# Attention of the first two layers: values held still, probabilities moving, outputs by feature

### What is the reference?

```python
for l in range(DEPTH):
    h = rmsnorm(x, norm_g[l])
    c = split_columns(h @ w_in[l])
    y_a = flat(dilated_window_attention(heads(c["a_q"]), heads(c["a_k"]), heads(c["a_v"]), slopes_a))
    y_a = y_a * jax.nn.silu(c["a_gate"])
    y_b = flat(mla_attention(c["b_cq"], c["b_ckv"], c["b_kpe"], ...)) * jax.nn.silu(c["b_gate"])
    g_c = jax.nn.sigmoid(c["c_g"]).reshape(B, S, N_HEADS, 3)
    # nsa: three softmax attentions (compressed, selected, window) over the same queries
    #   gates[..., 0:1] * o_cmp + gates[..., 1:2] * o_slc + gates[..., 2:3] * o_win
    y_c = flat(nsa_attention(..., g_c, ...)) * jax.nn.silu(c["c_gate"])
    y_d = flat(stick_breaking_attention(heads(c["d_q"]), heads(c["d_k"]), heads(c["d_v"])))
    y_d = y_d * jax.nn.silu(c["d_gate"])
    merged = 0.0
    for i, y in enumerate((y_a, y_b, y_c, y_d)):
        gate = jax.nn.sigmoid(h @ w_merge[l, i] + b_merge[l, i])
        merged = merged + gate * (y @ w_branch[l, i])
    x = x + merged @ w_out[l]
```

### What does the change do?

The probabilities are divided by their sum (and in branch `c` multiplied by the gate of their way) before they are turned. The turned probabilities then move through TensorE against values that stay as weights, so that results come out by feature; two heads of a pair go to the two halves of the columns. The gates are projected by feature too (`gate_T`, and 128 columns at a time for branch `a`), the gated result is written straight into `f.yT`, and `finish_branch` is gone. The projection of `b gate` moves from behind `values` of branch `a` to ahead of its `turned`.

```diff
+    def head(p, h):
+        return p[64 * (h % 2):64 * (h % 2) + 64, S * (h // 2):S * (h // 2) + S]
 ...
-                t.wait_ge(*act(f"{T} exp{i}"))
+                t.wait_ge(*dve(f"{T} pn{i}"))
                 tr(...)
         def values():
+            p = tile(f"{T} pv", (dve, f"{T} o"))
             for i in (1, 0):
-                p = tile(f"{T} pv{i}", (dve, f"{T} o{i}"))
                 t.wait_ge(*act(f"{T} pt{i}"))
-                mm([(p[:, u * 64:(u + 1) * 64], m.PTb[i][:, (u * (i + 1) + s) * P:(u * (i + 1) + s + 1) * P], vals(h, s), s == 0, s == i)
-                    for u, h in enumerate(HORD) for s in range(i + 1)], f"{T} pv{i}")
+            mm([(head(p, h)[:, s * P:S], vals(h, s), m.PT[s][:, HORD.index(h), :], s == 0, s == 1)
+                for k in range(2) for s in range(2) for h in (2 * k, 2 * k + 1)], f"{T} pv")
 ...
-        def finish_branch(b):
-            p = tile(L + f"yT{b}", (act, L + f"yT{b} out"))
-            t.wait_ge(*dve(L + f"y{b}"))
-            tr([(p[:, k * 256 + i * P:k * 256 + i * P + P], f.y[:, i, k * P:(k + 1) * P], idn)
-                for k in range(2) for i in range(NT)], L + f"yT{b}")
+        def gate_T(name, wn, kw, c0):
+            p = tile(L + name, (dve, L + name))
+            t.wait_ge(*m.w.landed(L + wn))
+            mm(proj_T(wcols(m.w(L + wn), KT, kw), hT, KT, [(p[:, 512 * n:512 * n + 256], slice(c0 + n * P, c0 + n * P + P)) for n in range(2)]),
+               L + name)
 ...
-        lv = proj_tok(hT, wcols(m.w(L + "in1"), KT, 512), KT, [pv[:, 512 * i:512 * i + 512] for i in range(NT)], slice(0, 512))
+        def a_v(i, ks):
+            mm([(pv[:, 512 * i:512 * i + 256], hT[:, k, i * P:(i + 1) * P], wv[:, k, 0:256], k == 0, k == KT - 1) for k in ks],
+               L + f"a v{i}" if ks[-1] == KT - 1 else None)
+        def a_gate(i, n, ks):
+            mm([(pv[:, 256 + 512 * n + i * P:256 + 512 * n + i * P + P], wv[:, k, 256 + n * P:256 + n * P + P], hT[:, k, i * P:(i + 1) * P],
+                 k == 0, k == KT - 1) for k in ks], L + f"a gate{i}{n}" if ks[-1] == KT - 1 else None)
 ...
         scores()
         fill(1)
+        gate_T("b gate", "in3", 512, 0)
         turned()
         fill(1)
         values()
-        tok_major("b gate", "in3", 256, 512, 0, (dve, L + "b gate"))
-        finish_branch(0)
         p = tile(L + "b cT", (dve, L + "b cT"))
         t.wait_ge(*dve(L + "b cq normed"))
 ...
+    # VectorE
+    def normed(n, T, SL, guard, gated=None):
+        ri = sums(n, T, guard)
+        if gated is not None:
+            tt(ri.rearrange("p (a j) -> p a j", a=2), ri.rearrange("p (a j) -> p a j", a=2), gated, MUL)
+        p4 = m.Pb[int(n)][:, 0:4 * SL].rearrange("p (u n) -> p u n", u=4)
+        tt(p4, p4, bc(ri.unsqueeze(2), [P, 4, SL]), MUL, f"{T} pn{n}")
 ...
         def outputs():
-            for i in (1, 0):
-                d4 = dst(i).rearrange("p (j a) n -> p a j n", j=2)
-                v.wait_ge(*pe(f"{T} pv{i}"))
-                tt(d4, ps(f"{T} pv{i}")[:, 0:256].rearrange("p (a j n) -> p a j n", a=2, j=2),
-                   bc(ri[i].rearrange("p (a j) -> p a j", a=2).unsqueeze(3), [P, 2, 2, 64]), MUL, f"{T} o{i}")
+            v.wait_ge(*pe(f"{T} pv"))
+            into(ps(f"{T} pv")[:, 0:512].rearrange("p (k s) -> p k s", k=2), f"{T} o")
 ...
+        def gated_into(b):
+            return lambda o, name: (tt(f.yT[b], o, gate[b], MUL, name), dve.name(L + f"y{b}"))
 ...
         summed()
+        gate_of("b gate", 1)
         fill()
         outputs()
-        tt(y, y, gate, MUL, L + "y0")
```

More of the change, by code:

```diff
@@ L327, in memory @@
     m.tfirst = arena[:, 0:at[0]]
-    m.Sb, m.Pb, m.PTb = ([carve(512), carve(1024)] for _ in range(3))
+    m.Sb, m.Pb = ([carve(512), carve(1024)] for _ in range(2))
+    m.PT = [carve(1024).rearrange("p (u n) -> p u n", u=4), carve(512).rearrange("p (u n) -> p u n", u=4)]
+    m.PTn = flat(m.PT[0])[:, 0:S]
     f = m.first = Memory()
-    f.gate, f.y = (carve(512).rearrange("p (t n) -> p t n", t=NT) for _ in range(2))
+    f.gate = [carve(512).rearrange("p (k s) -> p k s", k=2) for _ in range(2)]
     f.yT = [carve(512).rearrange("p (k s) -> p k s", k=2) for _ in range(4)]
@@ L355, in memory @@
     f.kcd, f.vcb = carve(32), carve(256)
-    at[0] = b0 + 512
-    f.ob = carve(512).rearrange("p (t n) -> p t n", t=NT)
     f.sp, f.lg = [m.Sb[1], m.Sb[0]], [m.Pb[1], m.Pb[0]]
@@ L588, in merge @@
                 t.wait_ge(*m.w.landed(wn))
-                t.wait_ge(*act(L + f"yT{b} out"))
+                t.wait_ge(*dve(L + f"y{b}"))
                 mm(proj_T(w, f.yT[b], 2, [(p[:, n * 256:(n + 1) * 256], slice((4 * half + n) * P, (4 * half + n + 1) * P))
@@ L601, in first_layer @@
         pv = tile(L + "a v", (dve, L + "a gate"))
-        lv = proj_tok(hT, wcols(m.w(L + "in1"), KT, 512), KT, [pv[:, 512 * i:512 * i + 512] for i in range(NT)], slice(0, 512))
+        wv = wcols(m.w(L + "in1"), KT, 512)
+        def a_v(i, ks):
[4 more added lines that the diff above has]
+                 k == 0, k == KT - 1) for k in ks], L + f"a gate{i}{n}" if ks[-1] == KT - 1 else None)
         h_ready(0)
@@ L605, in first_layer @@
             t.wait_ge(m.half_landed, 16)
-            mm(lv[:4])
+            a_v(0, range(4))
+            a_gate(0, 1, range(4))
         t.wait_ge(*m.w.landed(L + "in1"))
-        mm(lv[4 if l == 0 else 0:KT], L + "a v0")
+        a_v(0, range(4 if l == 0 else 0, KT))
+        a_gate(0, 1, range(4 if l == 0 else 0, KT))
+        a_gate(0, 0, range(KT))
         norm_in(l, 1)
@@ L614, in first_layer @@
         h_ready(1)
-        mm(lv[KT:], L + "a v")
+        a_v(1, range(KT))
+        for n in range(2):
+            a_gate(1, n, range(KT))
+        pe.name(L + "a v")
         mm(lc[KT:], L + "b c")
@@ L687, in first_layer @@
         fill(1)
-        finish_branch(1)
         ps.held.discard(ps.of[L + "c cmp"])
@@ L708, in first_layer @@
             p = tile(L + f"n tr{i}", (act, L + f"n pt{i}"))
-            t.wait_ge(*act(L + f"n exp{i}"))
+            t.wait_ge(*dve(L + f"n pn{i}"))
             tr([(p[:, 0:P], m.Pb[i][:, 0:P], idn)], L + f"n tr{i}")
@@ L713, in first_layer @@
         scores()
+        p = tile(L + "n pv", (dve, L + "n o"))
         for i in (1, 0):
-            p = tile(L + f"n pv{i}", (dve, L + f"n o{i}"))
             t.wait_ge(*act(L + f"n pt{i}"))
-            mm([(p[:, 0:256], m.PTb[i][:, 0:P], f.vcb, True, True)], L + f"n pv{i}")
+        mm([(p[:, S * k:S * k + S], f.vcb[:, k * P:k * P + P], m.PTn, True, True) for k in range(2)], L + "n pv")
         heads_T("d k", "in6", 512, 0, 1, (act, L + "d kT"))
@@ L727, in first_layer @@
                  qT[64 * hh:64 * hh + 64, j, s * P:S], True, True) for j in range(2) for hh in range(2)], L + f"d z{s}")
-        tok_major("c gate", "in5", 256, 512, 0, (dve, L + "c gate"))
-        tok_major("d gate", "in7", 256, 256, 0, (dve, L + "d gate"))
+        gate_T("c gate", "in5", 512, 0)
+        gate_T("d gate", "in7", 256, 0)
         fill(1)
-        finish_branch(2)
         p = tile(L + "d sum0", (dve, L + "d s0"))
@@ L746, in first_layer @@
         t.wait_ge(*dve(L + "d v"))
[L747 to L754, removed]
+        mm([(head(p, h)[:, s * P:S], v[:, s, h * 64:(h + 1) * 64], f.lg[s].rearrange("p (u n) -> p u n", u=4)[:, HORD.index(h), :],
+             s == 0, s == 1) for k in range(2) for s in range(2) for h in (2 * k, 2 * k + 1)], L + "d pv")
         fill(2)
-        finish_branch(3)
         merge(1)
@@ L1577, in sums, with attn @@
         return sm
-    def attn(T, was, scale, bias, dst):
-        ri = {}
+    def normed(n, T, SL, guard, gated=None):
[4 more added lines that the diff above has]
+        tt(p4, p4, bc(ri.unsqueeze(2), [P, 4, SL]), MUL, f"{T} pn{n}")
+    def attn(T, was, scale, bias, into):
         def scored():
@@ L1587, in scored, with summed @@
                 scores(str(i), T, ps(f"{T} score{i}"), m.Sb[i], P * (i + 1), scale, bias(i), False)
-        def summed():
+        def summed(gated=None):
             for i in (1, 0):
-                ri[i] = sums(str(i), T, False)
+                normed(str(i), T, P * (i + 1), False, gated and gated(i))
         def outputs():
-            for i in (1, 0):
-                d4 = dst(i).rearrange("p (j a) n -> p a j n", j=2)
-                v.wait_ge(*pe(f"{T} pv{i}"))
-                tt(d4, ps(f"{T} pv{i}")[:, 0:256].rearrange("p (a j n) -> p a j n", a=2, j=2),
-                   bc(ri[i].rearrange("p (a j) -> p a j", a=2).unsqueeze(3), [P, 2, 2, 64]), MUL, f"{T} o{i}")
+            v.wait_ge(*pe(f"{T} pv"))
+            into(ps(f"{T} pv")[:, 0:512].rearrange("p (k s) -> p k s", k=2), f"{T} o")
         return scored, summed, outputs
@@ L1603, in first_layer, with gate_of @@
         f, L = m.first, f"l{l} "
-        y, gate, tmp = f.y, f.gate, f.tmp
-        def gate_of(n, t0=0):
+        gate, tmp = f.gate, f.tmp
+        def gate_of(n, b, t0=0):
             v.wait_ge(*act(L + n + " sigmoid"))
```

(63 more changed lines are left out.)

### What did one profiled run look like?

One profiled execution on the slowest core, in us unless ns is written; L12 is line 12 of the kernel. 1 busy time (PEld: TensorE's weight loads), 2 busy tenths in 40 slices (PEclk: granted clock), 3 DMA queues, 4 the chain that ended last, 5 costly groups with the idle time before them and its releaser, 6 DMA issues.

```text
span 1993.6 us, 30675 instructions
## 1 busy us (share of the span) xinstructions
PE 1651.8 (83%) x13266; PEld 1046.2 (52%) x13266; DVE 654.3 (33%) x1153; ACT 371.0 (19%) x739; POOL 190.7 (10%) x91
## 2 busy tenths in 40 slices
PE   9999999999999997766566897999887767766664
PEld 6998976998986754222122332767854223221211
DVE  1355431355431464111111123573365212111103
ACT  1344211444201341000000011331211000000001
POOL 2231322231320000000000000000300000000000
PEclk9999999999999997988998898999997989888887
DMA  9342444342444456999999997222155999999994
GB/s 376 106 161 102 153 156 169 100 166 86 165 194 184 173 211 254 426 427 426 427 426 428 425 395 284 85 85 77 56 234 220 426 429 424 426 429 425 429 426 187
DMA packets 48230, 537.14 MB, mean 269 GB/s; under 512 B 4532, under 2 KB 12980, under 8 KB 15032
## 3 DMA queue, kind: packets, MB, share of 16 engines
q1 hardware_dynamic: 46752, 528.27, 64.8%
q10 hardware_dynamic: 1304, 6.51, 0.8%
HBM read 533.71 MB, written 1.05 MB: 268 GB/s over the span
## 4 chain that ended last, share of the span: by engine, by line
PE 58%; DMA 33%; DVE 5%; ACT 2%; issue 1%; POOL 0%; DVEq 0%; ACTq 0%; POOLq 0%
PE ps L447 48%; DMA arena<-in_moe_w_gu 27%; PE ps L459 7%; DMA ring<-in_moe_w_gu 5%; PE ps L465 3%; ACT arena L2379 1%; DVE x L1512 1%; DVE arena L1512 1%; DVE arena L1501 1%; ACT arena L2383 0%; PE ps L454 0%; DVE small L1506 0%; DVE small L1535 0%; DVE hb L1501 0%; ACT L2379 0%
## 5 line engine op out<-in xcount | busy, mean ns | idle before, releaser
L459 PE MATMUL ps<-arena 128*32 128x512 f32 (+1 forms) x1348 | 205.7, 692 | 85.4 <-DMA arena<-in_moe_w_gu 63.9
L2383 ACT ACTIVATE arena<-ps 128x512 f32<-128x512 f32 (+4 forms) x150 | 95.3, 636 | 899.1 <-PE ps L459 501.5
L459 PE MATMUL ps<-ring,arena 128*32 128x512 f32 x1248 | 176.7, 697 | 92.3 <-DMA ring<-in_moe_w_gu 71.6
L1501 DVE TENSOR_TENSOR arena<-arena,ps 128x256 f32<-128x256 f32 (+2 forms) x106 | 52.9, 499 | 495.0 <-ACT arena L2379 440.7
L447 PE MATMUL ps<-hT,ring 128*128 128x256 f32 (+2 forms) x1280 | 208.5, 322 | 0.2 <-DVE arena L1512 0.2
L447 PEld LDWEIGHTS ps<-hT,ring 128*128 128x128 f32 (+1 forms) x1280 | 184.9, 185 | 20.2 <-issue 1.8
L447 PE MATMUL ps<-arena 64*64 64x64 f32 (+8 forms) x2080 | 161.6, 295 | 28.6 <-ACT arena L2677 22.2
L459 PEld LDWEIGHTS ps<-arena 128*32 128x32 f32 (+1 forms) x1348 | 49.4, 126 | 225.0 <-DMA arena<-in_moe_w_gu 98.1
L447 PEld LDWEIGHTS ps<-arena 64*64 64x64 f32 (+3 forms) x2080 | 109.3, 154 | 78.1 <-ACT arena L2677 49.4
L459 PEld LDWEIGHTS ps<-ring,arena 128*32 128x32 f32 x1248 | 38.1, 119 | 207.2 <-DMA ring<-in_moe_w_gu 101.7
L447 PE MATMUL ps<-ring,hT 128*128 128x256 f32 (+3 forms) x512 | 140.5, 432 | 0.9 <-DVE hT L1524 0.9
(11 more groups left out here) (199 smaller groups left out, 1788.3 us busy)
## 6 DMA issues: line engine op xcount, KB each, us to landing
arena<-in_moe_w_gu SPq DMA_DIRECT2D x57, 2048.0 KB, 41.9
ring<-in_moe_w_gu SPq DMA_DIRECT2D x49, 2048.0 KB, 41.4
ring<-in_moe_w_down SPq DMA_DIRECT2D x35, 2048.0 KB, 41.4
arena<-in_moe_w_down SPq DMA_DIRECT2D x29, 2048.0 KB, 41.3
extra<-in_moe_w_gu SPq DMA_DIRECT2D x22, 2048.0 KB, 41.5
ring<-in_w_merge SPq DMA_DIRECT2D x16, 2048.0 KB, 8.5
ring<-in_w_in SPq DMA_DIRECT2D x9, 2048.0 KB, 7.4
ring<-in_attn_w_qkv SPq DMA_DIRECT2D x6, 2048.0 KB, 7.2
```

Source lines behind the costliest of these rows:

```text
L459: i = t.matmul(o, l, r, start=first, stop=last, skip_group_check=True)
L1501: v.tensor_tensor(o, a, b, op).then_inc(*dve.one(name))
L2383: s.activation(o, a, ACT.Copy).then_inc(*act.one(name))
```

### How long did it take before?

| | before |
|---|---|
| time, median of 3 runs | 1991.49 us (1991.07 to 1996.47) |
| the profiled execution: time / span | 1995.43 us / 1993.6 us |
| TensorE matmul busy | 1651.8 us (83%) |
| VectorE busy | 654.3 us (33%) |
| ScalarE busy | 371.0 us (19%) |
| mean granted TensorE clock | 0.929 |
| chain that ended last | TensorE 58%, DMA 33%, VectorE 5% |

### Did it help?

The kernel needs nearly the same time, 0.20% more.

The changed kernel takes 1998.75 us (median of 20 runs, 1993.01 to 2003.33) against 1995.61 us for the kernel before (20 runs, 1990.35 to 1999.76): ratio 1.0020, 95% interval 1.0012 to 1.0029. It is slower by 0.2%: 3.1 us between the medians, 4 us by the ratio, although TensorE has less to do.

What follows compares the result with a forecast made beforehand. TensorE, busy nearly all the time in the first two layers, was the bound. Per layer 7.0 + 2 - 0.8 gained, 5.7 - 1.2 lost: 3.7 us; two layers 7 us, 6 counted: 1985.5 us, range 1979.5 to 1991.

Steps and rivals of the forecast that it cites:

- Saved work: TensorE, each layer: value products 7.0 us less over five sets, finished branches' transposes 2 us less, split projection 0.8 us more.
- The stand at b's normalised inputs: Second branch, each layer: the moved gate projection no longer covers normalising of its inputs, so TensorE stands some 3.7 us.
- The stand at the compressed branch: Compressed branch, each layer: division ahead of the transposes adds short VectorE operations that little else covers, 1 us.
- The copy uncovered by shorter value products: Each layer: shorter value products leave another VectorE copy uncovered, 1 us of new wait.
- The exponentials' wait hidden by the earlier gate: Ahead of the first transposes: the second branch's gate projection, 7.12 us, hides the exponentials, removing 2.4 us of waits in two layers.
- The prediction's named way to a loss: Value products: halves don't run side by side, a set stays 2.8 us, kernel ends at 1998 us; chance of slower 0.10.

### Why was the prediction wrong?

The prediction was 1985.5 us, 6 us under the 1991.49 us known then from three runs; twenty runs put the kernel before at 1995.61 us, and the changed one at 1998.75 us, a loss of 3 to 4 us. The main cause of the measured outcome: the change took some 15.6 us of work from TensorE in the two first layers, but put VectorE operations straight ahead of TensorE's next step, so that TensorE stood 13.7 us there (2.6 us before) and ran some 7.6 us longer at a lowered clock behind the three longest stands. With half of a projection that was already there moved into one gap, and GpSimd's sums moved away from VectorE's operations in another, the same kernel took 1981.7 us, a ratio of 0.9931 to the kernel before.

**Saved work: right.** The sum had 7.0 us from the value products, 2 us from the transposes of finished branches and 0.8 us more for branch a's split projection: 8.2 us gained for a layer. A set of value products went from 2.79 to 1.52 us (forecast 1.4), so 6.4 us for five sets; the transposes gave 1.75 us; splitting branch a's projection cost 0.3 us. That is 7.8 us for a layer. The two column halves do run side by side. The Trainium skill, TensorEngine Tiling (Array Packing), Theoretical Speedup, gives up to twofold for a dimension of 64 or less; the trace agrees, as eight matmuls of 256 and 128 columns took 1.52 us; one after another they would take 2.8 us, an estimate from the lengths of such matmuls in the kernel before (0.445 and 0.246 us).

**The stand at b's normalised inputs: right in size, wrong in price.** With the gate's projection gone from there, TensorE was to wait for VectorE to normalise the second branch's inputs. The prediction gave 3.7 us for a layer; the trace shows 3.2 us. The first step that failed is that it counted a stand as the time in which TensorE stands and nothing else. Behind this one the granted clock was 0.50, 1.2 GHz; the next projection (c q, branch c's queries) took 9.32 and 9.37 us in place of 7.07 us, and six transposes 1.51 in place of 0.82 us: 2.9 us more for a layer. With half of that projection moved into the gap, it and the transposes ran at a granted clock of 1.00 (7.3 and 0.82 us) and the layers ended 8.7 us earlier. The Trainium skill, TensorE: Matmul & The Clock Gate, Part 1, says that the array's clock is halved when the engine has been idle and restored by activity. The trace agrees: 1.00 before the stand, 0.50 from 84 to 88 us behind it, 0.69 and then 1.00 as TensorE worked on.

**The stand at the compressed branch: right in the first layer, by luck, and far too small in the second.** The prediction gave 1 us for division ahead of that branch's transposes, from four short VectorE operations of 1.32 us. This term is the second step that failed: the first layer showed 0.95 us, the second 4.5 us, and 1.6 us of low clock behind it. In the second layer two operations on four columns took 1.66 and 2.23 us in place of 0.17 us, each until a GpSimd sum of 128x1024 ended. With GpSimd's sums held back until the next branch's probabilities (the window one's) were divided, they took 0.17 and 0.16 us, the stand 0.95 us, and the kernel 1988.96 us, ratio 0.9970. The prediction took each operation's length from where it ran alone. In the first layer the division started at 163.80 us and a GpSimd sum at 163.82 us; with half of c q moved into the earlier gap, a sum started 0.04 us ahead of the product of that branch, and the stand was 3.11 us. The kernel before already had an operation of four columns that took 1.52 us, until a GpSimd sum ended, at this place of the second layer. The Trainium skill, SBUF — State Buffer, SBUF: two separate sides, says that GpSimd and a VectorE operation in a performance mode with two ports, or with two SBUF inputs, exclude each other for a whole instruction. The trace agrees for products with both inputs in SBUF, which were held; tensor-scalar operations with one tensor input were held too, and the trace does not show their mode. A reciprocal of 0.18 us was not held (67.65 us, while a GpSimd sum ran from 66.55 to 69.77 us).

**The copy uncovered by shorter value products: right.** A wait of 1 us for a VectorE copy was forecast, 0.94 us is in the trace, in each layer.

**The exponentials' wait hidden by the earlier gate: right, and incomplete.** The 2.4 us of waits for ScalarE's exponentials went. The gate's projection also hides the division, which the prediction did not name there, whose two operations of branch a take 2.3 and 2.45 us beside GpSimd. With the gate's projection put back behind the values, TensorE stood 5.4 us at these transposes in the first layer and the kernel took 2003.72 us, ratio 1.0056. So the gate's place did not make the loss; it was the better of two places.

**The sum.** For both layers: 15.6 us saved, 11.1 us of added stands, 7.6 us of low clock (2.94 + 2.99 + 1.63), so a loss of 3.1 us; the ends of the two layers lie 4.0 us apart. The second layer's terms add up to its loss (4.0 us); the missing 0.9 us lies in the first layer, whose terms give a gain of 0.9 us where the trace shows none, and was not traced further. The prediction's own terms gave a gain of 7.4 us; with the low clock (7.6 us) and GpSimd's part of the stands (3.5 us) it would have come out slower by some 4 us. The prediction's named way to a loss, halves that do not run side by side, did not occur; that its 1998 us is near the measured time is luck.

### What carries over to other kernels?

Where an engine is busy almost without gaps, as TensorE was here, work that is taken from it also takes away the cover of somebody else's latency: before moving an operation ahead of TensorE's next step, write down which work of TensorE covers it and for how long, and keep one independent projection for each such place. A stand of TensorE can cost more than its own length: look at the granted clock behind it and price the half-rate work too, here another 2.9 us for 3.2 us. The length of a VectorE operation is to be taken from a stretch in which GpSimd does what it will be doing there, however few columns the operation has; and two operations that miss each other by 0.02 us in one trace are to be counted as a possible collision.

### What did the runs show of the hardware?

- A stand of almost the same length did not cost the same each time. Behind 3.18 us and 3.17 us c q took 9.32 and 9.37 us; in the run with GpSimd's sums held back it took 7.89 us in the second layer, behind 3.17 us; with half of c q moved, scores behind a stand of 3.11 us ran at their usual 2.64 us (granted clock 1.00), while those behind 4.66 us took 4.55 us (0.55). Why was not tested.
- GpSimd's hold on VectorE came with small operations as with large ones: a product of 4 columns (0.17 us alone) took 2.23 us, one of 512 columns (0.69 us alone) 2.45 us. It works the other way too: a GpSimd sum that takes 2.36 us took 3.22 us beside the division. The changed kernel's first layer, GpSimd and VectorE (the sum ends at 69.77 us):

```profile
66.55 3.22 POOL L2890 TENSOR_TENSOR extra<-ring,extra 128x1024 f32<-128x1024 f32 x1
67.65 0.18 DVE L1526 RECIPROCAL small<-small 128x4 f32<-128x4 f32 x1
67.86 2.45 DVE L1507 TENSOR_TENSOR arena<-arena,small 128x512 f32<-128x512 f32 x1
```

- Moving work earlier changed which operations collide: the first layer's gating product, free of GpSimd in the changed kernel, took 2.32 us once it came some 5 us sooner (158.27 in place of 163.60 us), just behind the start of a GpSimd sum.
